# A longer ring of weight slots for the experts, and another order of the first block's head norms

**Profiler page.** One profiled execution on the slowest core, in us unless ns is written; L12 is line 12 of the kernel. 1 busy time (PEld: TensorE's weight loads), 2 busy tenths in 40 slices (PEclk: granted clock), 3 DMA queues, 4 the chain that ended last, 5 costly groups with the idle time before them and its releaser, 6 DMA issues.

```text
span 2083.3 us, 21716 instructions
## 1 busy us (share of the span) xinstructions
PE 2004.8 (96%) x8126; PEld 1105.4 (53%) x8126; DVE 898.7 (43%) x1829; ACT 371.7 (18%) x767; POOL 93.0 (4%) x185
## 2 busy tenths in 40 slices
PE   8989999998999999799999999989999999999997
PEld 5556666545666658554443444447765443444442
DVE  3354553245355417856776666662534111011102
ACT  2321000033100010121111111112332111111111
POOL 1111110011111000000000000000000000000000
PEclk9999999999999999999999999999998999999999
DMA  7326885333488742529999999983251999999995
GB/s 265 139 81 245 300 326 222 135 122 121 157 317 313 273 162 81 202 80 416 430 428 429 428 429 428 428 321 122 81 202 41 408 427 428 428 429 428 428 428 249
DMA packets 109523, 592.64 MB, mean 284 GB/s; under 512 B 16663, under 2 KB 21270, under 8 KB 84886
## 3 DMA queue, kind: packets, MB, share of 16 engines
q1 hardware_dynamic: 96406, 541.48, 64.4%
q0 software_dynamic: 13056, 50.33, 6.4%
HBM read 590.74 MB, written 1.05 MB: 284 GB/s over the span
## 4 chain that ended last, share of the span: by engine, by line
PE 81%; DMA 12%; DVE 3%; POOL 1%; issue 1%; ACT 1%; SPq 0%; POOLq 0%; DVEq 0%; ACTq 0%
PE bank L1100 23%; DMA ring<-in_moe_w_up 12%; PE bank L758 11%; PE bank L771 11%; PE bank L982 7%; PE bank L694 6%; PE bank L1084 6%; PE bank L1091 3%; PE bank L895 3%; PE bank L1002 3%; PE bank L806 1%; PE bank L1215 1%; PE bank L1233 1%; PE bank L1262 1%; POOL rstd L619 1%
## 5 line engine op out<-in xcount | busy, mean ns | idle before, releaser
L1100 PE MATMUL bank<-ring,work 128*64 128x512 f32 x3072 | 672.9, 594 | 16.3 <-DMA ring<-in_moe_w_up 16.3
L1100 PEld LDWEIGHTS bank<-ring,work 128*64 128x64 f32 x3072 | 221.3, 137 | 436.2 <-issue 435.7
L2391 DVE SCALAR_TENSOR_TENSOR work<-work 128x512 f32<-128x512 f32 x384 | 258.6, 746 | 5.1 <-DVE work L2388 4.9
L758 PE MATMUL bank<-hT,ring 128*128 128x256 f32 x1024 | 223.5, 380 | 0.7 <-ACT hT L1373 0.7
L771 PE MATMUL bank<-ring,work 128*128 128x512 f32 x512 | 222.5, 593 | 0.0
L758 PEld LDWEIGHTS bank<-hT,ring 128*128 128x128 f32 x1024 | 194.8, 190 | 32.2 <-issue 6.9
L2395 DVE SCALAR_TENSOR_TENSOR work<-work,bank 128x512 f32<-128x512 f32 x32 | 21.9, 686 | 391.8 <-ACT work L1570 391.8
L2120 DVE SCALAR_TENSOR_TENSOR work<-ring,cond,work 128x512 f32<-128x512 f32 x168 | 126.3, 752 | 85.8 <-DMA ring<-in_ada_w 80.5
L771 PEld LDWEIGHTS bank<-ring,work 128*128 128x128 f32 x512 | 97.4, 190 | 115.4 <-issue 114.6
L982 PE MATMUL bank<-hT,ring 128*128 128x256 f32 x608 | 137.3, 388 | 0.3 <-ACT hT L1487 0.3
L694 PE MATMUL bank<-ring,hT 128*128 128x512 f32 (+1 forms) x320 | 135.0, 579 | 0.0
(11 more groups left out here) (384 smaller groups left out, 1517.6 us busy)
## 6 DMA issues: line engine op xcount, KB each, us to landing
ring<-in_moe_w_gate SPq DMA_DIRECT2D x64, 2048.0 KB, 15.4
ring<-in_moe_w_up SPq DMA_DIRECT2D x64, 2048.0 KB, 17.1
ring<-in_moe_w_down SPq DMA_DIRECT2D x64, 2048.0 KB, 12.7
ring<-in_ada_w POOLq DMA_DIRECT2D x48, 1024.0 KB, 9.3
ring<-in_w_up SPq DMA_DIRECT2D x16, 2048.0 KB, 12.8
ring<-in_w_down SPq DMA_DIRECT2D x16, 2048.0 KB, 10.0
ring<-in_w_in SPq DMA_DIRECT2D x10, 2048.0 KB, 8.0
ring<-in_cd_w_in SPq DMA_DIRECT2D x6, 2048.0 KB, 9.1
```

The source lines that it names most:

```text
L758: last = pe.matmul(B(4 + b)[:, (c % 2) * S:(c % 2) * S + S], w[:, k, c * P:c * P + P], hT[:, k, :], start=(k == 0), stop=(k == DT - 1))
L1100: last = pe.matmul(b[h, :], x[:, k, h], w[e][:, k, c0:c0 + 512], start=(k == 0), stop=(k == kk - 1))
L2391: mo.do(dve.scalar_tensor_tensor(fl(bias[:, h]), mask_b, rbt[:, bass.ds(12 * bk + h, 1)], fl(bias[:, h]), ALU.mult, ALU.add))
```

**Old kernel.**

- time, median of 3 runs: 2087.37 us (2086.3 to 2092.24)
- the profiled execution's own time: 2085.26 us
- its span: 2083.3 us
- PE busy: 2004.8 us (96%)
- DVE busy: 898.7 us (43%)
- ACT busy: 371.7 us (18%)
- DMA: 592.64 MB, mean 284 GB/s
- granted PE clock, mean: 0.986
- chain that ended last: PE 81%, DMA 12%, DVE 3%

**Task.**

```python
SEQ, D_MODEL, DEPTH = 256, 1024, 2

def first_block(x, ...):                # two layers
    for l in range(DEPTH):
        x = hybrid_layer(x, ...)
    return x

def hybrid_layer(x, ...):
    proj = rms_norm(x, g_mix_norm) @ w_in
    ...
    hm = mlstm_chunkwise(mq, mk, mv, m_i + b_igate, m_f + b_fgate)          # 4 heads of 128
    hm = rms_norm(hm, g_mlstm_out) * jax.nn.sigmoid(m_o).reshape(B, S, MLSTM_HEADS, MLSTM_DV)
    ha = rms_norm(moba_attention(aq, ak, av), g_moba_out)                   # 4 heads of 64
    hl = rms_norm(causal_block_attention(lq, lk, lv), g_mla_out)            # 4 heads of 64
    mix = jnp.concatenate([hm, ha, hl], axis=-1)
    x = x + mix @ w_out
    h2 = rms_norm(x, g_mlp_norm)
    return x + jnp.square(jax.nn.relu(h2 @ w_up)) @ w_down

def second_block(x, c, ...):            # two layers: conv_mixers, then attn_mixers, each with experts
    for i in range(DEPTH):
        ...
        h = modulate(rmsnorm(x, norm_g[i, 1]), sh2, sc2)
        x = x + g2[:, None, :] * hier_moe(h, ..., moe_w_gate[i], moe_w_up[i], moe_w_down[i])
    return rmsnorm(x, final_norm_g)

def hier_moe(h, ...):                   # 32 experts (1024 -> 512 -> 1024), the best 2 of each token
    def expert_block(args):
        xb, e = args
        return (jax.nn.silu(xb @ w_gate[e]) * (xb @ w_up[e])) @ w_down[e]
```

**Patch.** It touches two places. For the experts there are now up to nine slots. A seventh slot is a new tile, `seventh`, in which the first block's small tables lie until they are done with; an eighth is the space of the bias tables, and a ninth is half in `work` and half in `hT`. The first expert stage uses seven slots, the second nine, both in the plain order of the units. The quads' instructions are written out one after the other on PE and SyncE, instead of a loop over quads (PE) or pairs (SyncE). The matmul that clears the result's banks reads `xres` instead of `hT`, and the final gain is loaded after the last product. In the first block VectorE takes the squares of the mLSTM heads first, multiplies these heads with their output gate, takes the squares of the MoBA heads and then applies both roots; PE starts the transposes of the mLSTM heads ahead of those of the MoBA heads, and the last `out_product` is issued after the transposes of the MLA heads. GpSimd scales a mean square and adds epsilon in one instruction.

```diff
@@ -130,33 +130,42 @@
         bank = ctx.enter_context(nc.psum_tensor("bank", [P, 8, 512], F32))
 
         ring = sb("ring", [P, 6, UNIT])
+        seventh = sb("seventh", [P, UNIT])
+        end7 = [0]
+
+        def first_only(n, parts=P):
+            end7[0] += n
+            assert end7[0] <= UNIT, end7[0]
+            return seventh[0:parts, end7[0] - n:end7[0]]
+
+        qmask, smask = first_only(S), first_only(3 * P)
+        pickh = first_only(HM * P, HM).rearrange("p (h n) -> p h n", h=HM)
+        rows4 = first_only(4 * S, HM).rearrange("p (q s) -> p q s", q=4)
+        rowsC, colsC, same32 = first_only(P), first_only(P), first_only(P)
+        inv_len = first_only(len(STATS) * 16).rearrange("p (i n) -> p i n", i=len(STATS))
+        sq8, eps16, cond, gbc = first_only(256), first_only(16), first_only(DT), first_only(320)
+        trig = first_only(8 * TT * 24).rearrange("p (i t j) -> p i t j", i=8, t=TT)
+        ada_bias = first_only(L2 * 48).rearrange("p (l n) -> p l n", l=L2)
...
+        base2 = [16 * L1 * (UNITS1 // RING1 + (1 if r == U_LORA % RING1 else 0)) for r in range(RING1)] + [0]
         landed3 = [sem(f"landed3_{i}") for i in range(CD_RING)]
         sM = {n: sem(f"{n}_m") for n in (
             "logits_ps", "exp_in", "exp_out", "sel_ready", "rank_ps", "passes_ready", "zero_ready", "own_loop", "p_ready", "pickg_ready", "gathered",
             "xt_drained", "g_filled", "u_filled", "tanh_done", "g_free", "a_ready", "at_filled", "at_drained",
             "pg_filled", "pg_drained", "y_filled", "y_drained", "last_scatter")}
-        landedM = [sem(f"landed_m{j}") for j in range(6)]
+        landedM = [sem(f"landed_m{j}") for j in range(9)]
+        whole = lambda ap: [ap]
+        SLOT = [whole(ring[:, j, :]) for j in range(6)] + [whole(seventh[:, :]), whole(work[:, 0:UNIT]),
+                                                           [work[:, UNIT:UNIT + 2048], hT[:, :, :].rearrange("p k s -> p (k s)")]]
+        RING_OF = ((1, 2, 3, 4, 6, 5, 0), (6, 1, 2, 4, 5, 7, 3, 0, 8))
+        UNITS = 6 * (NE // 2)
+        USES = [[sum(RING_OF[i][j % len(RING_OF[i])] == z for j in range(UNITS)) for z in range(9)] for i in range(L2)]
+
+        def slot_of(i, j):
+            return RING_OF[i][j % len(RING_OF[i])]
+
+        def rows_of(i, j, k):
+
+            kk = 4 if j % 6 >= 4 else DT
+            parts = SLOT[slot_of(i, j)]
+            n = kk // len(parts)
+            return parts[k // n].rearrange("p (k n) -> p k n", k=n)[:, k % n, :]
+
+        def unit_landed(i, j, q, n0):
+            z = slot_of(i, j)
+            nth = sum(slot_of(i, x) == z for x in range(j + 1))
+            runs = USES[0][z] * q + nth if i == 0 else USES[0][z] * n0 + USES[1][z] * q + nth
+            return landedM[z], 16 * len(SLOT[z]) * runs
+
+        def unit_used(j, pairs):
+            kind = j % 6 // 2
+            return ("g_filled", "u_filled", "y_filled")[kind], (pairs + j // 6) * (1, 1, 2)[kind] + (2, 2, 4)[kind]
         moe_w = [a[n].rearrange("l e (p k) n -> l e p k n", k=DT) for n in ("moe_w_gate_2", "moe_w_up_2")] + [
             a["moe_w_down_2"].rearrange("l e (p k) n -> l e p k n", k=4)]
...
-            def moe_load(i, e, kind, slot):
-                if kind == 2:
-                    dst = ring[:, slot, :].rearrange("p (k n) -> p k n", k=4)
-                else:
-                    dst = ring[:, slot, :].rearrange("p (k n) -> p k n", k=DT)
-                sp.dma_start(dst, moe_w[kind][i, e]).then_inc(landedM[slot], 16)
-
-            def moe_pairs(i, it0, first):
+            def moe_load(i, j):
+                kind, e = j % 6 // 2, 2 * (j // 6) + j % 2
+                parts = SLOT[slot_of(i, j)]
+                n = (4 if kind == 2 else DT) // len(parts)
+                for h, part in enumerate(parts):
+                    sp.dma_start(part.rearrange("p (k n) -> p k n", k=n), moe_w[kind][i, e][:, n * h:n * h + n, :]).then_inc(landedM[slot_of(i, j)], 16)
+
+            def moe_units(i, pairs, j0):
+
+                ahead = len(RING_OF[i])
+                for j in range(j0, UNITS):
+                    if j >= ahead:
+                        name, value = unit_used(j - ahead, pairs)
+                        sp.wait_ge(sM[name], value)
+                        stand(sp, s["passed"])
+                    moe_load(i, j)
+
+            def moe_first(i, units):
+
+                for j in units:
+                    moe_load(i, j)
+
+            def moe_stream(i, before):
 
                 m = sM
-                with sp.Fori(first, PAIRS) as pr:
-                    it = it0 + pr
-                    for kind, (name, value) in enumerate((("g_filled", it + 1), ("u_filled", it + 1), ("y_filled", 2 * it + 2))):
-                        sp.wait_ge(m[name], value)
-                        stand(sp, s["passed"])
-                        for e in range(2):
-                            moe_load(i, 2 * pr + e, kind, 3 * e + kind)
-
-            def moe_first(i, slots):
-
-                for slot in slots:
-                    moe_load(i, slot // 3, slot % 3, slot)
-
-            def moe_stream(i, before):
-
-                m = sM
-                moe_pairs(i, before * PAIRS, 1)
+                moe_units(i, before * PAIRS, len(RING_OF[i]))
                 sp.wait_ge(m["passes_ready"], i + 1)
                 n = sp.value_load(passes_i[i][0:1, 0:1], min_val=1, max_val=4)
                 with sp.If(n > 1):
 
                     with sp.Fori(1, n) as q:
-                        moe_pairs(i, (q + before) * PAIRS, 0)
+                        sp.wait_ge(m["y_filled"], 2 * PAIRS * (q + before) + 2)
+                        stand(sp, s["passed"])
+                        moe_units(i, (q + before) * PAIRS, 0)
                 return n
 
             sp.wait_ge(s2["job_filled"], JOB2["ab9"] + 1)
             moe_small(0)
-            moe_first(0, (3, 1, 4, 2))
+            moe_first(0, range(5))
             sp.wait_ge(s2["out_filled"], 1)
             moe_first(0, (5,))
             sp.wait_ge(s2["out_half"], 4)
-            moe_first(0, (0,))
+            moe_first(0, (6,))
             n0 = moe_stream(0, 0)
             moe_small(1)
...
@@ -541,23 +571,34 @@
                 if j >= CD_RING:
                     sp.wait_ge(s2["job_filled"], JOB2[last_job[j - CD_RING]] + 1)
                 else:
-                    name, value = (("g_filled", 1), ("u_filled", 1), ("y_filled", 2), ("g_filled", 1))[j]
-                    sp.wait_ge(sM[name], value * PAIRS * n0 + value)
+                    last = max(x for x in range(UNITS) if slot_of(0, x) == j)
+                    name, value = unit_used(last, PAIRS * (n0 - 1))
+                    sp.wait_ge(sM[name], value)
                     stand(sp, s["passed"])
                 if j < CD_OUT:
                     c, n = COLS_OF_CD[j]
                     sp.dma_start(wide2(j, n, DT, CD_RING), cd_in[:, :, c:c + n]).then_inc(landed3[j % CD_RING], 16)
                 else:
                     sp.dma_start(wide2(j, 1024, 4, CD_RING), cd_out[j - CD_OUT]).then_inc(landed3[j % CD_RING], 16)
+                if j == CD_RING - 1:
+                    sp.wait_ge(sM["y_filled"], 2 * PAIRS * n0 + 2)
+                    moe_first(1, (0,))
             sp.wait_ge(s2["job_filled"], JOB2["vd1"] + 1)
             moe_first(1, (1, 2))
             sp.wait_ge(s2["scores"], 16)
-            moe_first(1, (4, 5))
+            moe_first(1, (3, 4))
+            sp.wait_ge(s2["masked"], 16)
+            stand(sp, s["passed"])
+            sp.wait_ge(s2["job_filled"], JOB2["gate1b"] + 1)
+            moe_first(1, (5,))
             sp.wait_ge(s2["out_filled"], 2)
-            moe_first(1, (3,))
+            moe_first(1, (6,))
             sp.wait_ge(s2["out_half"], 8)
-            moe_first(1, (0,))
-            moe_stream(1, n0)
+            moe_first(1, (7,))
+            sp.wait_ge(sM["logits_ps"], 2)
+            moe_first(1, (8,))
+            n1 = moe_stream(1, n0)
+            sp.wait_ge(sM["y_filled"], 2 * PAIRS * (n0 + n1) + 2)
             sp.dma_start(fin_g, a["final_norm_g_2"].unsqueeze(0).broadcast_to([P, D])).then_inc(s2["final_in"], 16)
             for t in range(TT):
...
@@ -612,9 +653,12 @@
                 parts = STATS[i][1]
                 cols = sum(n for _, n, _ in parts)
                 pool.wait_ge(s["stat_ready"], len(STATS) * l + i + 1)
-                own.do(pool.tensor_tensor(stat[:, i, 0:cols], stat[:, i, 0:cols], inv_len[:, i, 0:cols], ALU.mult))
-                own.wait()
-                own.do(pool.tensor_tensor(stat[:, i, 0:cols], stat[:, i, 0:cols], eps16[:, 0:cols], ALU.add))
+                if len(parts) == 1:
+                    own.do(pool.tensor_scalar(stat[:, i, 0:cols], stat[:, i, 0:cols], 1.0 / parts[0][2], EPS, ALU.mult, ALU.add))
+                else:
+                    own.do(pool.tensor_tensor(stat[:, i, 0:cols], stat[:, i, 0:cols], inv_len[:, i, 0:cols], ALU.mult))
+                    own.wait()
```

(105 more changed lines are left out.)

**Forecast.** In the expert stages two close limits were seen, full DMA at 428 GB/s (58.7 us a quad) and PE (57.40 us). Gains of 5 + 8.5 (expert stages) + 6 + 1.5 (heads, drains) = 21 us gave 2066 us, range 2059 to 2077.

**Outcome.** Change in run time: -1.4%.

The changed kernel takes 2059.36 us (median of 4 runs, 2059.16 to 2064.64) beside 2086.84 us for the kernel before on the same chip; the ratio is 0.9862, with a 95% interval of 0.9844 to 0.988. That is 28.8 us less than the 2087.37 us of before, with an interval of 25 to 33 us. The profiled executions have spans of 2083.3 and 2057.2 us, 26.1 us apart, and this is the difference that can be placed.

The account below looks back on a forecast made before the run.

Parts of the forecast that it names:

- The expert stages are set by the DMA's pace once the lead is used up: Expert stages: a quad takes 57.40 us without a wait, 58.73 us at the DMA's pace, losing 1.3 us each.
- First stage, one unit more, 5 us: First expert stage: one more weight unit ahead, worth 4.9 us against waits of about 8 us; counted as 5 us.
- Second stage, three units more, all of the wait, 8.5 us: Second expert stage: three more units, 14.7 us, exceed its wait, so its whole half goes, 8 to 9 us.
- The head part, 6 us of waits for the heads and 1.5 us of drains: First block: the 3.1 us wait per layer goes, 6 us over two layers, plus about 1 us per layer from drains.
- The way to end slower, PE's written-out code fetched beside the full DMA: Expert quads on PE: sixteen each losing 2 us to late fetches, 32 us against 21 gained, 2098 us; slower: 0.04.

**Why the prediction was wrong.**

The kernel became faster for the reasons given, but by more: a gain of 21 us was forecast, 2066 us with 2059 as the lower end. Measured were 28.8 us by the ratio, which puts 2087.37 us at 2058.6, just below that end (the median is 2059.36 us). The main cause of the gain is the longer ring: nine slots in place of six in the second expert stage, seven in the first. With six slots in both and all else as in the changed kernel, the time was 2090.7 us, 31 us more. With the ring changed, its written-out code included, and the head order of before, the gain was 16.7 us; with the head order changed and the ring of before, 11.5 us.

- **The expert stages are set by the DMA's pace once the lead is used up.** Right. A quad (four experts) took 57.4 us without waits and 58.7 us with them before. In the second stage now all take 57.4 us, and PE is busy for 104.00 of 104 us.
- **First stage, one unit more, 5 us.** Too high in the profiled executions: 436.5 became 433.3 us, 3.2 us. The unit was there, but the rest came at a slightly slower pace: from the end of the first gate product to the landing of the last up units, 88 units took 436.2 us before (4.96 us each) and 87 took 433.0 us now (4.98 us each), which gives 1.7 us back.
- **Second stage, three units more, all of the wait, 8.5 us.** Near: 436.6 became 426.9 us, 9.7 us. With seven slots there it took 433.4 us, so one unit is worth 3.3 us and the next two the other 6.5.
- **That six slots run as evenly as in one execution** was taken for granted, and it is a part of the miss. The kernel before itself was profiled in an execution of 2085.26 us, while the median of 13 executions taken with the experiments is 2089.39 us. With the head order alone, six slots and the same expert code, the longest of five executions took 441.0 and 439.8 us for the stages: after one wait of 2.3 us the granted clock fell (0.72 over 6 us), the up product took 8.78 in place of 7.09 us, and 25 us later the DMA had too little to do (256 GB/s over 5 us). In the three kernels with seven slots or more, each stage is within 0.1 us of 433.3 us (seven slots) or 426.9 us (nine). This fits the ring's gain of 16.7 us by the ratio of medians beside 12.9 us between the first two profiles.
- **The head part, 6 us of waits for the heads and 1.5 us of drains.** This is the step that failed, in its size: the first block gave 11.8 us. All three parts of it were off. The wait for the heads went from 6.3 to 3.1 us and not to nothing, 3.2 us in place of 6. The waits for ScalarE's drains, 4.8 us, went altogether, in place of the 1.5 us counted (1 us a layer was named, which makes 2). Together these are 8.0 us, near the 7.5 forecast: two errors that cancel, which is luck. What the sum left out was TensorE's clock. In the first layer PE stood still for 3.15 and then 1.42 us ahead of the output product, and the granted clock was 0.50 behind it, so that 16 matmuls took 9.64 in place of 7.13 us, 2.5 us more. The other 1.3 us are spread over smaller places. With the old order and the long ring the fall showed in both layers (8.99 and 9.56 us); with PE's wait filled by other products in neither, at 7.13 us each; in the kernel before not in the second layer. The Trainium skill describes the same sequence, a wait, then a start at the slow clock, in "TensorE: Matmul & The Clock Gate", section "HAM oscillation — how this bites in real kernels". The traces agree in three of four such places, with 1.9 to 2.5 us for each fall.
- **The router ahead of the second expert stage** gave 1.4 us that no term had. It went with a clock of 1.00 where the kernel before had 0.65 (8 us each): a group of 32 matmuls there took 3.70 in place of 5.67 us. The two kernels with the head order alone or the ring alone kept 5.7 us, and the three others with the head order and the experts written out, with six or seven slots, had 3.7 us; why is open.
- **The way to end slower, PE's written-out code fetched beside the full DMA,** was not idle, though it did not win. With the head order and six slots the kernel took 2090.7 and 2090.9 us with PE's quads written out (SyncE's loads written out, or in a loop), and 2079.1 us with loops: about 12 us, of the 32 us feared. In 370 us 13 packets of instructions came in place of one, and 2.0 MB fewer weights. The longer ring covers this: with the same 13 packets and seven slots 157.42 MB of weights came, as against 154.82 MB with six and 156.82 MB with six and loops, and with nine slots PE waits for nothing. The Trainium skill ("Runtime: NRT & Kernel Launch", section "Instruction fetch mechanics") says that code is fetched in blocks of 16 KiB, at a cost that is mostly hidden, and that taken branches are one reason to prefer unrolled code. The block size agrees (1.06 MB in 65 packets in the changed kernel). No loss shows with nine slots; with six the kernel with loops was the faster one. That the fetches cause the loss was not isolated.

**What to carry to other kernels.**

Where PE's need (57.4 us for a quad) and the DMA's pace (58.7 us) lie within a few per cent of each other, units that are fetched ahead in idle stretches pay until PE no longer waits: here about 3.3 us for each unit of 4.9 us. Count how many of them the whole stretch needs: one was too few for a stage of 437 us, three were enough and gave 9.7 us, two were not tried. A ring with no spare slot can turn a small delay into two more, a fall of the clock and a DMA that runs dry, so look at several executions before taking an even one as the rule. When a wait on TensorE is removed, read the duration of the matmuls behind it as well: they may be at half clock, and that is part of the gain. Count the waits behind it too: here the drains were worth more than the wait itself.

**What the runs showed of the hardware.**

- The same 32 matmuls of the experts' up product took 7.09 us at full clock and 8.78 us with the fall behind a wait of 2.3 us; the 16 of 128x512 took 7.13 and 9.64 us. The length of the wait alone does not settle it. Behind about 3.15 us the clock fell in three of four cases. In the kernel with six slots and written-out code an up product behind a wait of 1.98 us took 8.78 us (from 1183.80 us on), and one behind a wait of 3.00 us took 7.09 us (from 1124.19 us on).
- With six slots and the DMA full, PE's code written out in place of a loop went with 0.19 MB more of instructions in 370 us and 2.0 MB fewer weights; with seven slots the instructions came as well and the weights were not fewer.
